# Trainium2 decoder-block kernel: GpSimd adds the MLP's down products to h in three groups, and the first down pair gets two short steps

## The chip, the cores and the metric

One Trainium2 chip, one of its cores. The metric is the device time of one execution in microseconds (us), the median of the runs.

## What is computed

One layer of a decoder, 256 tokens by 2048 channels, everything in float32. After a mixing half (attention, state space, pooling and retention branches) comes the part that the change touches, the MLP, and then a gated embedding and a last norm:

```python
v = rms_norm(h, g_mlp[i])
h = h + jnp.square(jax.nn.relu(v @ w_mlp_up[i])) @ w_mlp_down[i]
h = h + jax.nn.sigmoid(h @ w_ple_gate[i]) * (p[i] @ w_ple_proj[i])
```

`w_mlp_up` is 2048 x 8192, `w_mlp_down` 8192 x 2048.

## The kernel before

**Products in three parts.** TensorE multiplies in float32r. Every float32 operand is split into a high part (ScalarE copies it into an fp32r buffer, `split_hi`, L456) and a low part (VectorE subtracts the high part from the original, `split_lo`, L463). Each product is then three matmuls of 512 columns: high x high, high x low, low x high (`three`, L1032 to L1034).

**Tiles.** Weights come from HBM as tiles of 256 rows by 512 columns (512 KB), loaded by the queue of SyncE (SP) into a ring `raw` of four slots. ScalarE and VectorE split tile t while TensorE works on tile t - 3 (`AHEAD` is 3). A slot is loaded again once VectorE has split its tile (`lo_done`), and its high part is overwritten once TensorE has used it (`tile_used`). A *unit* is 512 output columns over a depth of 2048, 8 tiles.

**The MLP.** It is done in four groups (g = 0 to 3) of 2048 hidden columns. A group has four *pairs* of units: pairs 0 and 1 make the hidden columns (up), pairs 2 and 3 multiply them by the down weights. A pair walks through 16 tile places i = 0 to 15 in `PAIR_ORDER`: steps j = 0 to 5 with both units' tiles side by side (i = 2j, 2j + 1), then j = 6, 7 of the first unit (i = 12, 13) and of the second (i = 14, 15). A full step j takes both tiles with 8 block products of three matmuls, 24 matmuls. A *short step* takes 7 block products, 21 matmuls (Strassen-like, with sums of the weight blocks and sums of the token blocks).

**What a short step needs.** The token sums: for the down side VectorE makes them with four small operations (`token_sums`, L2085 to L2088), of one half in pair 1 at i = 11 (for j = 2) and of the other in pair 2 at i = 5 (for j = 5), ScalarE copies them high and VectorE makes the low part (L2130). And the weight sums, in place of two plain low parts (L463, L463): VectorE makes the low part of the first tile (L2145), the sums `t_raw` (L2150, L2153, L2154), half a low part of the second tile (L2135) and the sums' low parts `t_low` (L2139 twice); ScalarE makes half a high part (L1364) and two copies of the sums (L1369 twice). All of that is done 3 places ahead. A table sets which steps are short: `SHORT = [(2, 5), (2, 5), (5,), (2, 5)]`, by pair, and `SHORT_FIRST = (5,)` for the very first pair. The products of a short step that belong to other output blocks gather in four temporary banks; at i = 12 VectorE combines them into `extra` (L2201 to L2204), which lies on the memory of `t_raw`.

**How a unit ends.** At i = 13 and i = 15 (`UNIT_ENDS`). Up: VectorE writes `relu[c]` = main bank + `extra[c]` (L2214); ScalarE applies relu, scale and square (L1382, L1385). Down: at i = 13 and 14 VectorE adds `extra[c]` to the residual h (L2208), and at the unit's end it adds the main bank to h (L2216).

**Turning the hidden units.** A hidden unit must be transposed before it can be the left operand of the down products. In pairs 1 and 2 VectorE transposes 32 x 32 blocks into a lane (L2100, at i = 0 for the unit c = 0 and i = 3 for c = 1), then GpSimd (8 copies, L1518) and ScalarE (8 copies, L1343) put the blocks in place, back in `relu[c]`; ScalarE makes the high part (L1350, at i = 5 and 9) and VectorE the low part `f_lo` (L2111, at i = 6 and 10). In pair 2 this is late work: TensorE waits at i = 8 of that same pair for the low part of the group's third hidden unit and at i = 12 for that of the fourth:

```python
                    if p == PAIRS // 2 and i in (0, TPU, TPU + TPU // 2):
                        pe.wait_ge(tp_lo, g * NCH + (TP_FF + {0: NCH - 2, TPU: NCH - 1}.get(i, NCH)))
```

**Order.** Every engine has its program written out by hand, in the order in which it stands: `pair_of_units` once for each engine. Group 0 stands before a loop, groups 1 and 2 are a loop on ScalarE and VectorE, group 3 stands after it; on TensorE the loop is groups 1 to 3.

Of the kernel before, what the change touches and what calls it, by code (L numbers as in the profile page):

```python
# [21 lines left out]
ALU = mybir.AluOpType  # L22
# [6 lines left out]
TT = S // P  # L29
# [3 lines left out]
NCH = D // CW  # L33
# [88 lines left out]

PAIRS = NCH
SEVEN = (2, 5)
SHORT = [(2, 5), (2, 5), (5,), (2, 5)]
SHORT_BEFORE = [sum(len(steps) for steps in SHORT[:p]) for p in range(PAIRS)]
SHORT_ALL = sum(len(steps) for steps in SHORT)
SHORT_FIRST = (5,)
# [1 line left out]

def short_steps(g, p):

    return SHORT_FIRST if p == 0 and isinstance(g, int) and g == 0 else SHORT[p]


def short_count(g, p, e, times, plus):

    if isinstance(g, int) and g == 0:
        return times * (sum(len(short_steps(0, q)) for q in range(p)) + e) + plus
    return g * (times * SHORT_ALL) + (times * (SHORT_BEFORE[p] + e - len(SHORT[0]) + len(SHORT_FIRST)) + plus)  # L140
PAIR_ORDER = [(j, c) for j in range(TPU - 2) for c in range(2)] + [(j, c) for c in range(2) for j in (TPU - 2, TPU - 1)]
UNIT_ENDS = [PAIR_ORDER.index((TPU - 1, c)) for c in range(2)]
PAIR_STEPS = 45

LEAD, BETWEEN = TPU - 2, 2

# [26 lines left out]
def hybrid_layer(nc, a, out):  # L173
    ctx = ExitStack()
    with ctx:
# [243 lines left out]
        temps_free = sem("temps_free")  # L419
        relu_done = sem("relu_done")  # L420
        half_in = sem("half_in")
        pair_step = sem("pair_step")

        sg = {n: sem(n) for n in (
# [365 lines left out]
        def _(pe):  # L790
# [305 lines left out]

            for p in range(PAIRS):
                pair_of_units(0, p)
            with pe.Fori(1, NFG) as g:
                for p in range(PAIRS):  # L1100
                    pair_of_units(g, p)
            pe.wait_ge(temps_free, NFG * PAIRS)

            for n in range(NCH):
# [395 lines left out]
        @block.gpsimd  # L1500
        def _(gp):
            gp.memset(z[:, 0, 0:P], 0.0).then_inc(zeros_done, 1)
            gp.memset(minus_half[:, :], -0.5).then_inc(power_set, 1)
            gp.wait_ge(power_set, 1)
            move(gp, J_KV, by_block(kv_t))
            move(gp, J_U5, z_cols(S50))
            gp.wait_ge(sg["cmp_sum"], 1)
            move(gp, J_PL, by_block(x_pad[:, :, PAD:PAD + S]))
            move(gp, J_RQ, z_cols(RQ0))
            move(gp, J_RK, z_cols(RK0))  # L1510
            move(gp, J_PC, pc_t.rearrange("p g t q -> p t g q"), NG)
            for hd in range(NH):
                move_prob(gp, hd)
            move(gp, J_RY, ry.rearrange("p t (k m) -> p t k m", k=4))
            for q in range((NFG + 1) * NCH):
                gp.wait_ge(strips_done, TP_FF + q + 1)
                for i in range(8):
                    ins = gp.tensor_copy(*pair_block(q % 2, i))  # L1518
                ins.then_inc(half_in, 1)
            gp.wait_ge(first_var, 1)  # L1520
            gp.tensor_tensor(rstd[:, 2, 0:1], ssq[:, 2, 0:1], minus_half[:, :], ALU.pow).then_inc(first_rstd, 1)

# [2 lines left out]
        def _(v):  # L1525
# [588 lines left out]
            def pair_of_units(g, p, linked, final=False):  # L2114
# [9 lines left out]
                for i in range(2 * TPU):  # L2124
# [74 lines left out]
                    if i == 12:  # L2199
# [3 lines left out]
                        linked(v.tensor_tensor(extra[:, 1, 1, :], temp_bank(p, 1), extra[:, 0, 1, :], ALU.add))  # L2203
                        linked(v.tensor_tensor(extra[:, 1, 0, :], temp_bank(p, 1), extra[:, 1, 0, :], ALU.add))  # L2204
                        v.sem_inc(temps_free, 1)
                    if i in (13, 14) and not up:
                        c = i - 13
                        linked(v.tensor_tensor(h_part(c), h_part(c), extra[:, c, :, :], ALU.add))  # L2208
                    if i in UNIT_ENDS:
                        c = UNIT_ENDS.index(i)  # L2210
                        group_ready(v, u, jj)
                        m = main_both(p, c).rearrange("p (t n) -> p t n", t=TT)
                        if up:
                            ins = v.tensor_tensor(relu[c].rearrange("p (t n) -> p t n", t=TT), m, extra[:, c, :, :], ALU.add)  # L2214
                        else:
                            ins = v.tensor_tensor(h_part(c), m, h_part(c), ALU.add)  # L2216
                        ins.then_inc(grp_free, 2)
# [213 lines left out]
```

## Time and profile before

| What | Value |
|---|---|
| Time, median of 3 runs (lowest to highest) | 1551.68 us (1551.67 to 1551.78) |
| The profiled execution's own time | 1551.78 us |
| Its span in the profile | 1550.0 us |
| TensorE busy | 1541.4 us (99%), 7105 matmuls |
| VectorE busy | 1269.4 us (82%) |
| ScalarE busy | 955.1 us (62%) |
| GpSimd busy | 287.4 us (19%) |

The span is what the hardware profiler saw of the execution; what lies around it is 1.78 us. The busy time of an engine is the time in which it worked on at least one instruction. Matmuls overlap in the records, so the mean of one is longer than the distance between two.

### The profile page before, as it was taken

To read this page: it belongs to the slowest core of one execution; us is meant where nothing else is said; L and a number is where in the kernel's file an instruction comes from. 1 tells how busy PE (TensorE), PEld (TensorE's weight loads), DVE (VectorE), ACT (ScalarE), POOL (GpSimd) and SP (SyncE) were. 2 spreads that over 40 slices of the span, in tenths; PEclk is the share of its full clock that TensorE was granted. 3 is DMA by queue.
4 is the path that set the end of the run, shared out by engine and by line. 5 is a ranking of instruction groups with operands and counts; after the bars stand their busy time and mean duration, and the time that the engine had idled before them with its cause. 6 is when DMAs were issued, how large, how long until landed. Compare 5 with 4: busy or idle time off the path is not lost.

```text
span 1550.0 us, 20497 instructions
## 1 busy us (share of the span) xinstructions
PE 1541.4 (99%) x7105; PEld 1272.5 (82%) x7105; DVE 1269.4 (82%) x1554; ACT 955.1 (62%) x1308; POOL 287.4 (19%) x407
## 2 busy tenths in 40 slices
PE   9999999999999999999999999999999999999998
PEld 8888887878878888888888888888888888888887
DVE  6679988768999867996689888889879888889965
ACT  6564466655444555666778844776458755776754
POOL 0222276543000000000004200330004200423300
PEclk9999999999999999999999999999999999999999
DMA  9765567565666667876656656565655665556663
GB/s 329 265 198 192 156 206 236 191 214 177 195 215 205 190 230 278 277 248 244 200 192 195 197 193 215 190 207 189 202 204 190 204 212 187 189 195 204 229 199 127
DMA packets 93761, 324.17 MB, mean 209 GB/s; under 512 B 10864, under 2 KB 14448, under 8 KB 93296
## 3 DMA queue, kind: packets, MB, share of 16 engines
q1 hardware_dynamic: 93536, 322.88, 62.7%
q8 instruction: 44, 0.72, 0.2%
q14 instruction: 37, 0.30, 0.1%
q10 hardware_dynamic: 144, 0.26, 0.1%
HBM read 312.62 MB, written 10.49 MB: 208 GB/s over the span
## 4 chain that ended last, share of the span: by engine, by line
PE 99%; ACT 0%; ACTq 0%; issue 0%; POOL 0%; DVE 0%; POOLq 0%
PE ps L480 17%; PE ps L481 17%; PE ps L482 17%; PE ps L1033 15%; PE ps L1032 15%; PE ps L1034 15%; PE ps L811 0%; PE ps L1123 0%; PE ps L1122 0%; PE ps L1124 0%; PE ps L814 0%; PE ps L817 0%; PE ps L895 0%; PE ps L920 0%; PE ps L971 0%; PE ps L795 0%
## 5 line engine op out<-in xcount | busy, mean ns | idle before, releaser
L456 ACT ACTIVATE sb<-sb 128x1024 fp32r<-128x1024 f32 x525 | 551.8, 1058 | 465.4 <-PE ps L482 265.4
L463 DVE TENSOR_TENSOR sb<-sb,sb 128x1024 fp32r<-128x1024 f32 x498 | 609.0, 1234 | 171.9 <-ACT sb L456 163.9
L480 PE MATMUL ps<-sb,sb 128*128 128x512 f32 (+1 forms) x1152 | 448.3, 389 | 0.0
L481 PE MATMUL ps<-sb,sb 128*128 128x512 f32 (+1 forms) x1152 | 445.5, 387 | 0.0
L482 PE MATMUL ps<-sb,sb 128*128 128x512 f32 (+1 forms) x1152 | 445.4, 387 | 0.0
L1032 PE MATMUL ps<-sb,sb 128*128 128x512 f32 x997 | 387.8, 389 | 0.0
L1033 PE MATMUL ps<-sb,sb 128*128 128x512 f32 x997 | 387.8, 389 | 0.0
L1034 PE MATMUL ps<-sb,sb 128*128 128x512 f32 x997 | 387.8, 389 | 0.0
L1518 POOL COPY sb<-sb 32x256 f32<-32x256 f32 x160 | 139.7, 873 | 943.0 <-DVE sb L2100 937.0
L480 PEld LDWEIGHTS ps<-sb,sb 128*128 128x128 f32 x1152 | 216.3, 188 | 49.1 <-issue 4.2
L482 PEld LDWEIGHTS ps<-sb,sb 128*128 128x128 f32 x1152 | 216.3, 188 | 44.2
L481 PEld LDWEIGHTS ps<-sb,sb 128*128 128x128 f32 x1152 | 216.3, 188 | 43.0
L1034 PEld LDWEIGHTS ps<-sb,sb 128*128 128x128 f32 x997 | 187.2, 188 | 38.8
L1032 PEld LDWEIGHTS ps<-sb,sb 128*128 128x128 f32 x997 | 187.2, 188 | 38.8
L1033 PEld LDWEIGHTS ps<-sb,sb 128*128 128x128 f32 x997 | 187.2, 188 | 38.8
L576 POOL COPY sb<-sb 32x256 f32<-32x256 f32 (+1 forms) x112 | 76.0, 679 | 188.8 <-DVE sb L568 184.4
L596 POOL COPY sb<-sb 32x192 f32<-32x192 f32 x128 | 70.7, 552 | 49.2 <-PE ps L924 31.4
L1369 ACT ACTIVATE sb<-sb 128x1024 fp32r<-128x1024 f32 x54 | 57.4, 1062 | 21.1 <-DVEq L2155 13.9
L1343 ACT ACTIVATE sb<-sb 32x256 f32<-32x256 f32 x160 | 66.4, 415 | 4.3 <-DVE sb L2100 2.0
L2139 DVE TENSOR_TENSOR sb<-sb,sb 128x1024 fp32r<-128x1024 f32 x54 | 65.5, 1255 | 0.0
L2145 DVE TENSOR_TENSOR sb<-sb,sb 128x1024 fp32r<-128x1024 f32 x27 | 32.9, 1217 | 31.7 <-ACT sb L456 31.7
L550 ACT ACTIVATE ps<-ps 32x256 f32<-32x256 f32 x144 | 50.5, 351 | 5.5 <-DVE ps L539 3.6
(274 smaller groups left out, 1066.0 us busy)
## 6 DMA issues: line engine op xcount, KB each, us to landing
sb<-in_w_gate SPq DMA_DIRECT2D x128, 512.0 KB, 3.8
sb<-in_w_up SPq DMA_DIRECT2D x128, 512.0 KB, 3.9
sb<-in_w_down SPq DMA_DIRECT2D x128, 512.0 KB, 4.1
sb<-in_w_mix SPq DMA_DIRECT2D x56, 512.0 KB, 4.1
sb<-in_w_branch SPq DMA_DIRECT2D x32, 512.0 KB, 4.7
sb<-in_w_out SPq DMA_DIRECT2D x32, 512.0 KB, 4.2
sb<-in_w_pg SPq DMA_DIRECT2D x32, 512.0 KB, 4.3
gate_mem<-sb SPq DMA_DIRECT2D x16, 512.0 KB, 5.3
```

The costliest lines, as they stand in the source:

```text
L456: act.activation(whi[:, j % RING, :], raw[:, j % RING, :], ACT.Copy).then_inc(hi_done, 1)
L463: eng.tensor_tensor(wlo[:, j % RING, :], raw[:, j % RING, :], whi[:, j % RING, :].bitcast(F32), ALU.subtract).then_inc(lo_done, 1)
L480: pe.matmul(o, xh, w_h, start=first and k == 0, stop=False)
L481: pe.matmul(o, xh, w_l, start=False, stop=False)
L482: mm = pe.matmul(o, xl, w_h, start=False, stop=last and k == TK - 1)
L576: ins = gp.tensor_copy(dst[32 * r:32 * r + 32, :, :, 32 * q:32 * q + 32], lane_strips(n, blocks)[32 * q:32 * q + 32, r])
L596: ins = gp.tensor_copy(dst[32 * r:32 * r + 32, :, 32 * q:32 * q + 32], src[32 * q:32 * q + 32, r])
L1032: pe.matmul(o, xh, w_h, start=start, stop=False)
L1033: pe.matmul(o, xh, w_l, start=False, stop=False)
L1034: return pe.matmul(o, xl, w_h, start=False, stop=stop)
L1343: ins = act.activation(*pair_block(c, m), ACT.Copy)
L1518: ins = gp.tensor_copy(*pair_block(q % 2, i))
```

## The change

Two things change together.

- The table of short steps: pair 2 now has two short steps (j = 2 and 5), but in the last group it keeps one (`SHORT_LAST`). So three full steps become short ones, in groups 0, 1 and 2. TensorE's last group is written out behind its loop, since it differs now.
- In groups 0 to 2 VectorE no longer adds to h. It ends a down unit as it ends an up unit, `relu[c]` = main bank + `extra[c]`, and GpSimd adds `relu[c]` to h (`add_unit`, one operation of 128 x 1024 on two SBUF inputs). GpSimd does its four adds behind the four hidden units' copies of the group. VectorE waits for `h_added` before it overwrites `relu[c]`, in pair 3 and in pair 0 of the next group. Group 3 adds on VectorE as before.

```diff
--- before.py
+++ after.py
@@ -122,7 +122,8 @@
 
 PAIRS = NCH
 SEVEN = (2, 5)
-SHORT = [(2, 5), (2, 5), (5,), (2, 5)]
+SHORT = [(2, 5), (2, 5), (2, 5), (2, 5)]
+SHORT_LAST = (5,)
 SHORT_BEFORE = [sum(len(steps) for steps in SHORT[:p]) for p in range(PAIRS)]
 SHORT_ALL = sum(len(steps) for steps in SHORT)
 SHORT_FIRST = (5,)
@@ -130,17 +131,20 @@
 
 def short_steps(g, p):
 
-    return SHORT_FIRST if p == 0 and isinstance(g, int) and g == 0 else SHORT[p]
+    if isinstance(g, int) and (g, p) == (0, 0):
+        return SHORT_FIRST
+    return SHORT_LAST if isinstance(g, int) and (g, p) == (NFG - 1, 2) else SHORT[p]
 
 
 def short_count(g, p, e, times, plus):
 
-    if isinstance(g, int) and g == 0:
-        return times * (sum(len(short_steps(0, q)) for q in range(p)) + e) + plus
+    if isinstance(g, int):
+        before = [(h, q) for h in range(g + 1) for q in range(0, p if h == g else PAIRS)]
+        return times * (sum(len(short_steps(h, q)) for h, q in before) + e) + plus
     return g * (times * SHORT_ALL) + (times * (SHORT_BEFORE[p] + e - len(SHORT[0]) + len(SHORT_FIRST)) + plus)
 PAIR_ORDER = [(j, c) for j in range(TPU - 2) for c in range(2)] + [(j, c) for c in range(2) for j in (TPU - 2, TPU - 1)]
 UNIT_ENDS = [PAIR_ORDER.index((TPU - 1, c)) for c in range(2)]
-PAIR_STEPS = 45
+PAIR_STEPS = 44
 
 LEAD, BETWEEN = TPU - 2, 2
 
@@ -419,6 +423,7 @@
         temps_free = sem("temps_free")
         relu_done = sem("relu_done")
         half_in = sem("half_in")
+        h_added = sem("h_added")
         pair_step = sem("pair_step")
 
         sg = {n: sem(n) for n in (
@@ -1096,9 +1101,11 @@
 
             for p in range(PAIRS):
                 pair_of_units(0, p)
-            with pe.Fori(1, NFG) as g:
+            with pe.Fori(1, NFG - 1) as g:
                 for p in range(PAIRS):
                     pair_of_units(g, p)
+            for p in range(PAIRS):
+                pair_of_units(NFG - 1, p)
             pe.wait_ge(temps_free, NFG * PAIRS)
 
             for n in range(NCH):
@@ -1512,11 +1519,27 @@
             for hd in range(NH):
                 move_prob(gp, hd)
             move(gp, J_RY, ry.rearrange("p t (k m) -> p t k m", k=4))
-            for q in range((NFG + 1) * NCH):
+            def unit_moves(q):
+
                 gp.wait_ge(strips_done, TP_FF + q + 1)
                 for i in range(8):
                     ins = gp.tensor_copy(*pair_block(q % 2, i))
                 ins.then_inc(half_in, 1)
+
+            def add_unit(g, n):
+
+                gp.wait_ge(grp_free, g * (4 * NCH) + 2 * (G_FF + NCH + n + 1))
+                hc = h[:, :, n * C:(n + 1) * C]
+                gp.tensor_tensor(hc, hc, relu[n % 2].rearrange("p (t n) -> p t n", t=TT), ALU.add).then_inc(h_added, 1)
+
+            for g in range(NFG):
+                for q in range(NCH):
+                    unit_moves(g * NCH + q)
+                if g < NFG - 1:
+                    for n in range(NCH):
+                        add_unit(g, n)
+            for q in range(NCH):
+                unit_moves(NFG * NCH + q)
             gp.wait_ge(first_var, 1)
             gp.tensor_tensor(rstd[:, 2, 0:1], ssq[:, 2, 0:1], minus_half[:, :], ALU.pow).then_inc(first_rstd, 1)
 
@@ -2203,14 +2226,22 @@
                         linked(v.tensor_tensor(extra[:, 1, 1, :], temp_bank(p, 1), extra[:, 0, 1, :], ALU.add))
                         linked(v.tensor_tensor(extra[:, 1, 0, :], temp_bank(p, 1), extra[:, 1, 0, :], ALU.add))
                         v.sem_inc(temps_free, 1)
-                    if i in (13, 14) and not up:
+                    last_group = isinstance(g, int) and g == NFG - 1
+                    onto_h = not up and (last_group)
+                    if i == 13 and p == 2 and last_group:
+                        v.wait_ge(h_added, g * NCH)
+                    if i in (13, 14) and onto_h:
                         c = i - 13
                         linked(v.tensor_tensor(h_part(c), h_part(c), extra[:, c, :, :], ALU.add))
                     if i in UNIT_ENDS:
                         c = UNIT_ENDS.index(i)
                         group_ready(v, u, jj)
                         m = main_both(p, c).rearrange("p (t n) -> p t n", t=TT)
-                        if up:
+                        if not onto_h:
+                            if p == PAIRS - 1:
+                                v.wait_ge(h_added, g * NCH + (c + 1))
+                            if p == 0 and not first_pair:
+                                v.wait_ge(h_added, g * NCH + (c + 1 - NCH // 2))
                             ins = v.tensor_tensor(relu[c].rearrange("p (t n) -> p t n", t=TT), m, extra[:, c, :, :], ALU.add)
                         else:
                             ins = v.tensor_tensor(h_part(c), m, h_part(c), ALU.add)
```

In the new program the same operations stand 5 to 31 lines further down (L463 is L468, L2100 is L2123, L2145 is L2168, L2150 is L2173, L2111 is L2134, L2208 is L2235, L2214 is L2245). In its rows, sb_49 is `raw`, sb_50 and sb_51 the high and low weights, sb_122 `relu`, sb_127 h, sb_130 and sb_131 the sums `t_raw` and `t_low`, sb_133 `extra`.

VectorE at the beginning of pair 2 of group 0, from the transpose at i = 0 to the first two of the four operations of the token sums at i = 5, before:

```order
L2100 STREAM_TRANSPOSE sb_122<-sb_122 128x4x4x32 x2
L463 TENSOR_TENSOR sb_51<-sb_49,sb_50 128x1024 x3
L2100 STREAM_TRANSPOSE sb_141<-sb_122 128x4x4x32 x2
L463 TENSOR_TENSOR sb_51<-sb_49,sb_50 128x1024 x2
L2085 TENSOR_TENSOR sb_137<-sb_122 128x128
L2086 TENSOR_TENSOR sb_137<-sb_122 128x128
```

and with the change:

```order
L2123 STREAM_TRANSPOSE sb_122<-sb_122 128x4x4x32 x2
L2168 TENSOR_TENSOR sb_51<-sb_49,sb_50 128x1024
L2173 TENSOR_TENSOR sb_130<-sb_49 128x1024
L2176 TENSOR_TENSOR sb_130<-sb_130,sb_49 128x512
L2177 TENSOR_TENSOR sb_130<-sb_49,sb_130 128x512
L2158 TENSOR_TENSOR sb_51<-sb_49,sb_50 128x512
L2162 TENSOR_TENSOR sb_131<-sb_130,sb_132 128x1024 x2
L468 TENSOR_TENSOR sb_51<-sb_49,sb_50 128x1024
L2123 STREAM_TRANSPOSE sb_141<-sb_122 128x4x4x32 x2
L468 TENSOR_TENSOR sb_51<-sb_49,sb_50 128x1024 x2
L2108 TENSOR_TENSOR sb_137<-sb_122 128x128
L2109 TENSOR_TENSOR sb_137<-sb_122 128x128
```

In place of two of the three plain low parts between the transposes stand the seven operations of the short step, ahead of the second transpose and of all that follows it in pair 2.

VectorE at the end of pair 2 of group 0, from the last operation on the temporary banks to the first low part of pair 3, before:

```order
L2204 TENSOR_TENSOR sb_133<-ps,sb_133 128x512
L463 TENSOR_TENSOR sb_51<-sb_49,sb_50 128x1024
L2208 TENSOR_TENSOR sb_127<-sb_127,sb_133 128x2x512
L2216 TENSOR_TENSOR sb_127<-ps,sb_127 128x2x512
L463 TENSOR_TENSOR sb_51<-sb_49,sb_50 128x1024
L2208 TENSOR_TENSOR sb_127<-sb_127,sb_133 128x2x512
L463 TENSOR_TENSOR sb_51<-sb_49,sb_50 128x1024
L2216 TENSOR_TENSOR sb_127<-ps,sb_127 128x2x512
L463 TENSOR_TENSOR sb_51<-sb_49,sb_50 128x1024
```

and with the change:

```order
L2227 TENSOR_TENSOR sb_133<-ps,sb_133 128x512
L468 TENSOR_TENSOR sb_51<-sb_49,sb_50 128x1024
L2245 TENSOR_TENSOR sb_122<-ps,sb_133 128x1024
L468 TENSOR_TENSOR sb_51<-sb_49,sb_50 128x1024 x2
L2245 TENSOR_TENSOR sb_122<-ps,sb_133 128x1024
L468 TENSOR_TENSOR sb_51<-sb_49,sb_50 128x1024
```

Both adds of `extra` to h are gone, and the unit's end writes `relu` and no longer h.

GpSimd, the copies of group 0's last two hidden units, the new adds and the first copies of group 1, with the change:

```order
L1526 COPY sb_122<-sb_122 32x2x4x32 x8
L1526 COPY sb_122<-sb_141 32x2x4x32 x8
L1533 ISA
L1533 TENSOR_TENSOR sb_127<-sb_127,sb_122 128x2x512 x4
L1526 COPY sb_122<-sb_122 32x2x4x32 x8
```

Before, the copies of one group were followed by those of the next.

## Rows read from the trace of the kernel before

**Rows 1.** The page: the span, and the busy time of each engine.

```profile
span 1550.0 us, 20497 instructions
...
PE 1541.4 (99%) x7105; PEld 1272.5 (82%) x7105; DVE 1269.4 (82%) x1554; ACT 955.1 (62%) x1308; POOL 287.4 (19%) x407
```

**Rows 2.** Busy time of TensorE (x instructions) in stretches of group 0 and group 3.

```profile
780.00:940.00 160.00, 160.00 (x708) 1.00 0.61 200
...
1290.00:1450.00 160.00, 160.00 (x708) 1.00 0.59 198
```

**Rows 3.** Timeline of TensorE, group 1: first matmuls of pair 1, pair 2, its i = 8 and 12, pair 3.

```profile
988.72 0.39 PE L1032 MATMUL ps<-sb,sb 128*128 128x512 f32 x1
...
1030.88 0.39 PE L1032 MATMUL ps<-sb,sb 128*128 128x512 f32 x1
...
1052.63 0.39 PE L1032 MATMUL ps<-sb,sb 128*128 128x512 f32 x1
...
1062.84 0.39 PE L1032 MATMUL ps<-sb,sb 128*128 128x512 f32 x1
...
1073.71 0.39 PE L1032 MATMUL ps<-sb,sb 128*128 128x512 f32 x1
```

**Rows 4.** Timeline of VectorE in pair 2 of group 1 (start, duration, idle before and releaser).

```profile
1035.38 1.18 DVE L463 TENSOR_TENSOR sb<-sb,sb 128x1024 fp32r<-128x1024 f32 x1
1038.16 1.23 DVE L463 TENSOR_TENSOR sb<-sb,sb 128x1024 fp32r<-128x1024 f32 x1 [1.60 <-ACT sb L456]
1040.33 1.26 DVE L463 TENSOR_TENSOR sb<-sb,sb 128x1024 fp32r<-128x1024 f32 x1 [0.94 <-ACT sb L456]
...
1045.92 1.23 DVE L463 TENSOR_TENSOR sb<-sb,sb 128x1024 fp32r<-128x1024 f32 x1 [1.57 <-ACT sb L456]
1047.06 0.48 DVE L2085 TENSOR_TENSOR sb<-sb 128x128 f32<-128x128 f32 x1
...
1048.66 1.22 DVE L463 TENSOR_TENSOR sb<-sb,sb 128x1024 fp32r<-128x1024 f32 x1
1049.79 1.22 DVE L2111 TENSOR_TENSOR sb<-sb,sb 128x1024 fp32r<-128x1024 f32 x1
...
1051.80 1.23 DVE L2145 TENSOR_TENSOR sb<-sb,sb 128x1024 fp32r<-128x1024 f32 x1 [0.19 <-ACT sb L456]
...
1061.24 1.22 DVE L2111 TENSOR_TENSOR sb<-sb,sb 128x1024 fp32r<-128x1024 f32 x1
```

**Rows 5.** The same in pair 1 of group 1, which has two short steps already.

```profile
992.92 1.18 DVE L2145 TENSOR_TENSOR sb<-sb,sb 128x1024 fp32r<-128x1024 f32 x1
994.03 1.42 DVE L2150 TENSOR_TENSOR sb<-sb 128x1024 f32<-128x1024 f32 x1
...
1004.80 1.22 DVE L463 TENSOR_TENSOR sb<-sb,sb 128x1024 fp32r<-128x1024 f32 x1 [0.17 <-ACT sb L456]
...
1007.84 1.42 DVE L2111 TENSOR_TENSOR sb<-sb,sb 128x1024 fp32r<-128x1024 f32 x1
```

**Rows 6.** GpSimd's copies L1518: three in 1044.5:1045.4, three in 998.5:1000, two of the eights.

```profile
L1518 POOL COPY sb<-sb x3: 393/395/1302, 1043.3 to 1045.1; 32x256 f32<-32x256 f32 x3
...
L1518 POOL COPY sb<-sb x3: 763/1292/1295, 997.8 to 999.9; 32x256 f32<-32x256 f32 x3
...
1003.59 9.56 POOL L1518 COPY sb<-sb 32x256 f32<-32x256 f32 x8 [2.35 <-DVE sb L2100]
...
1162.38 8.20 POOL L1518 COPY sb<-sb 32x256 f32<-32x256 f32 x8 [114.11 <-DVE sb L2100]
```

**Rows 7.** Timeline of VectorE from the end of pair 2 into pair 3 of group 1.

```profile
1068.87 1.22 DVE L2208 TENSOR_TENSOR sb<-sb,sb 128x1024 f32<-128x1024 f32 x1
1070.19 1.23 DVE L2216 TENSOR_TENSOR sb<-ps,sb 128x1024 f32<-128x1024 f32 x1
...
1080.97 0.69 DVE L2154 TENSOR_TENSOR sb<-sb,sb 128x512 f32<-128x512 f32 x1
...
1093.37 1.23 DVE L2145 TENSOR_TENSOR sb<-sb,sb 128x1024 fp32r<-128x1024 f32 x1 [3.76 <-ACT sb L456]
```

## The prediction

> **What bounds the kernel now.** I read the page first. TensorE is busy for 1541.4 of a span of 1550.0 us, VectorE for 82%, GpSimd for 19% [rows 1]. The list of waits gave TensorE none in the MLP, and the windows agree: 160 us hold 160.00 us of TensorE and 708 matmuls in group 0, written out, as in group 3, in the loop [rows 2]. So a matmul of the MLP takes 160/708 = 0.226 us, the clock stays at its upper level (granted 1.00), and writing TensorE's last group out costs nothing. The timeline of TensorE says the same: pair 1 lasts 1030.88 - 988.72 = 42.16 us for 186 matmuls, pair 2 lasts 1073.71 - 1030.88 = 42.83 us for 189 [rows 3], 0.2267 us each. Work taken off TensorE is thus worth its full time, if nothing new makes TensorE wait. What could is VectorE, so I read its timeline against the two points at which TensorE asks for something finished in the same pair, i = 8 and i = 12 of pair 2.
>
> **The matmuls that go.** Three short steps more, each 3 matmuls less: 9 x 0.2267 = **-2.04 us**.
>
> **What VectorE has to finish in pair 2.** I count from the pair's first matmul (1030.88). TensorE reaches i = 8 at 1052.63 = 21.75 and i = 12 at 1062.84 = 31.96 [rows 3]. The low part that i = 8 wants (first L2111) is done at 1049.79 + 1.22 = 1051.01 = 20.13, that for i = 12 (second L2111) at 1061.24 + 1.22 = 1062.46 = 31.58 [rows 4]. The margins are 1.62 and only 0.38 us. The short step makes TensorE arrive 0.68 us earlier at both: 21.07 and 31.28. So the second margin is gone even if VectorE loses nothing.
>
> **What VectorE loses ahead of i = 8.** Nearest row: pair 1, which has the short step at j = 2 already, with the same transposes and copies beside it. There VectorE starts on the short step at 992.92, which is 4.20 after the pair's first matmul, and its fifth low part of the pair starts at 1004.80, 16.08 after it [rows 3, 5]. In pair 2 that place is 1035.38, 4.50 after the first matmul [rows 4], 0.30 later, since a low part of token sums stands ahead. 16.08 + 0.30 = 16.38, and the 0.17 idle there [rows 5] I leave in, since ScalarE shifts too. Then come one low part, 1.14; the token sums, which pair 1 has not here, 1048.66 - 1047.06 = 1.60 [rows 4]; the next low part and L2111. Are these two slowed by GpSimd? In pair 1 its copies for the second transpose run from 1003.59 for 9.56 us [rows 6], past this point (14.9 to 24.4 after the pair's start), and in that company an operation with two SBUF inputs takes 1.42 where it takes 1.22 alone (L2111 and L2150 in [rows 5], L2111 in [rows 4]). I take the slower case for both: 1.34 and 1.42. L2111 is done at 16.38 + 1.14 + 1.60 + 1.34 + 1.42 = 21.88, and 21.48 if both run alone. TensorE waits at i = 8 from 21.07, some 0.8 us.
>
> **From i = 8 to i = 12.** VectorE takes 1062.46 - 1051.01 = 11.45 us from one low part to the next, less 0.19 of waiting for ScalarE [rows 4], 11.26. TensorE takes 1062.84 - 1052.63 = 10.21 [rows 3]. So a wait at i = 8 isn't the end of it: VectorE is done at 21.88 + 11.26 = 33.14, against 31.28. Both waits together are 1.86, say **1.9 us in each of three groups, +5.7 us**. Bounds: VectorE loses nothing, L2111 at 20.13 as now: 20.13 + 11.26 - 31.28 = 0.1; or GpSimd's longer copies slow five operations more behind it by 0.2 each: 2.9. I take 1.9, which is nearest to the row of pair 1.
>
> **VectorE's adds that go.** Twelve L2208, each 1070.19 - 1068.87 = 1.32 us of VectorE's time [rows 7]. They stand at i = 13 and 14, behind the tight places, and pair 3 has 3.76 us of idle anyway [rows 7]: worth nothing. The unit's end itself (L2216, now L2245) stays one operation from PSUM.
>
> **GpSimd's adds.** Twelve of 128 x 1024. No row shows one. Lower bound: four copies of 256 columns alone, 4 x 0.39 = 1.6 us; upper: four in VectorE's company, 4 x 1.30 = 5.2 us [rows 6]. I take 2.3 us, nearer to the lower since one operation queues once and not four times. GpSimd has 114.11 us idle from one group to the next [rows 6], so its next copies aren't late. Its adds begin when a unit ends, VectorE overwrites that `relu` 40 us later, and the last group's first h operation is a whole group away: the waits for `h_added` cost nothing. But VectorE pays. A copy of 0.39 grows to 1.30 beside VectorE and pushes VectorE by 0.2 [rows 5, 6], so the two take turns, and an add of 2.3 us may hold VectorE for some 2.1. In pair 3 the last sum of the first short step ends at 1080.97 + 0.69 = 1081.66 [rows 7], and TensorE wants it at 1073.71 + 4 x 2.72 = 1084.59 [rows 3]: 2.9 us of margin, 5.6 with the two L2208 gone. Two holds of 2.1 fit. Cost nothing; without that cover, see the second rival. The Trainium skill ("SBUF — State Buffer", SBUF: two separate sides) says that GpSimd and a VectorE operation with two SBUF inputs lock each other out for the whole instruction; by its rule twelve holds would be added to VectorE where twelve L2208 leave, the direction of the rows. The price of the add it gives only for 2048 columns (4497 ns, "GPSIMD Engine Reference", 3.1), half of which is close to what I took.
>
> **Queues.** SP loads a slot once VectorE has split it; the short step delays tiles 8 and 9 of pair 2 by a few us, as it does in pair 1, where TensorE doesn't wait. ScalarE has the same additions as in pair 1.
>
> **The sum.** -2.04 + 5.7 = **+3.66 us** on the profiled execution's 1551.78, 1555.4; the median is 0.1 lower: **1555.3 us**, slower by 0.24%. About 0.2% (3.1 us) is what a measurement of this kernel can tell from no change.
>
> **The rivals.**
> - *Hidden (not slower).* VectorE's additional work for the short step is 4.9 us: from L2145 to the second L2111 are 9.44 us, less two low parts of 1.14 are 7.16 for a short step, less two more for the full step it replaces [rows 4]. Its idle time ahead of i = 8 is 1.60 + 0.94 + 1.57 = 4.1 us [rows 4]. Were this idle really usable, L2111 would be done at 20.13 + 0.8 = 20.9 or before. It decides below 20.4, where the waits sum to less than the 0.68 saved: 1549.9 to 1551.7, say 1550.5. For it: the sums nearly balance. Against: pair 1, where the same idle exists and L2111 still ends at 20.5 without the token sums.
> - *GpSimd's adds hold VectorE too long (much slower).* By the turns of [rows 5, 6] a hold above 2.8 us (5.6 / 2) makes TensorE wait at the first short step of pair 3 and again in the next group's pair 0. At 5.0 us that is 2 x 5.0 - 5.6 = 4.4 us at six places, +26: 1581; at 3.3 it is +6, 1561. For it: the upper bound, 5.2. Against: one operation has one turn to wait. This is also where the skill's lock rule would lead if the add were as long as my upper bound.
> - *The relief of VectorE reaches further* than I think and the pairs' starts, tight for it, get better: there is no TensorE wait to remove [rows 2], so nothing beyond -2.04 comes from it.
>
> **How the numbers follow.** Waits in pair 2 as reckoned: 0.70, from 1552.5 (1 us per group) to 1558.3 (2.9). Of it 0.43 lies above +3.1 us and 0.27 below. Hidden: 0.14, within 0.2%. Adds too long: 0.13, slower. Faster by over 0.2% needs 3.1 us where 2.04 is all there is: 0.03, for what I don't see. So faster 0.03, same 0.41, slower 0.56. The range, 1550.2 to 1559.0, takes the first case, most of the second and the mildest of the third; on its own the forecast's case is 1552.5 to 1558.3.
>
> **What would show it.** Right: 7096 matmuls; in groups 0 to 2 TensorE idle at i = 8 and i = 12 of pair 2, released by the L2111's new line (L2134), about 0.8 and 1.1 us; none in group 3; the adds about 2.3 us. Wrong: no idle time of TensorE there; or idle at the first short step of pair 3, which is the adds; or L2134 done before 20.4 us of the pair.

## The result, and the profile after

| | before | after |
|---|---|---|
| Time, median of 8 runs each | 1551.78 us (1551.57 to 1552.23) | 1556.65 us (1556.26 to 1556.98) |
| Ratio, 95% interval | | 1.003 (1.002 to 1.0041) |
| The profiled execution's own time | 1551.78 us | 1556.28 us |
| Its span | 1550.0 us | 1554.5 us |

The kernel became 4.87 us slower by the medians, 0.31%, and 4.5 us slower by the profiled executions. The page after (span, and busy time of each engine), to be held against [rows 1]:

```profile
span 1554.5 us, 20442 instructions
...
PE 1541.0 (99%) x7096; PEld 1269.7 (82%) x7096; DVE 1283.1 (83%) x1557; ACT 959.5 (62%) x1314; POOL 338.7 (22%) x419
```

TensorE has nine matmuls fewer and is busy for only 0.4 us less, while the span is 4.5 us longer. Busy shares say nothing of why: VectorE goes from 82% to 83%. The list of waits does (PE waiting for a line of another engine: us in total, times, longest):

```profile
PE ps L1037 <- DVE sb L2134: 4.9, 6, 1.0
PE ps L800 <- POOL sb L1509: 1.0, 1, 1.0
```

The second line lies ahead of the MLP and was there before. The first is new, six waits for the low part of a hidden unit. The timeline of TensorE places them, two in pair 2 of each of groups 0 to 2, at i = 8 and i = 12 (start, duration, in brackets the idle time before and its releaser); the row at 1031.90 is the first matmul of pair 2 in group 1:

```profile
883.36 0.50 PE L1037 MATMUL ps<-sb,sb 128*128 128x512 f32 x1 [0.73 <-DVE sb L2134]
...
894.41 0.50 PE L1037 MATMUL ps<-sb,sb 128*128 128x512 f32 x1 [0.55 <-DVE sb L2134]
...
1031.90 0.39 PE L1037 MATMUL ps<-sb,sb 128*128 128x512 f32 x1
...
1054.08 0.49 PE L1037 MATMUL ps<-sb,sb 128*128 128x512 f32 x1 [0.93 <-DVE sb L2134]
...
1065.43 0.49 PE L1037 MATMUL ps<-sb,sb 128*128 128x512 f32 x1 [0.85 <-DVE sb L2134]
```

A bracket is less than what a wait costs, since matmuls overlap in the records. The cost is read from starts: how much further the waiting matmul stands from the one before it than the usual 0.2267 us, and the same for the next one, which is 0.10 to 0.11 late too. That makes 0.89 + 0.11 and 0.71 + 0.10 in group 0, 1.10 + 0.10 and 1.01 + 0.10 in group 1, and 1.12 + 0.10 and 1.01 + 0.10 in group 2: **6.45 us**. Less the 2.04 us of the nine matmuls that is 4.41 us of the span's 4.5. (The few matmuls that follow stand some 0.23 us apart in place of 0.2267, 0.2 us in all, and the MLP begins 0.17 us earlier than before, at 776.39 against 776.56.) Group 3 has no such wait, and no other matmul of the MLP stands apart. I use this sum, the *extra distance*, for every kernel below.

VectorE in the same pair, against [rows 4] and [rows 5]:

```profile
1036.40 1.18 DVE L2168 TENSOR_TENSOR sb<-sb,sb 128x1024 fp32r<-128x1024 f32 x1
1037.50 1.42 DVE L2173 TENSOR_TENSOR sb<-sb 128x1024 f32<-128x1024 f32 x1
...
1048.30 1.23 DVE L468 TENSOR_TENSOR sb<-sb,sb 128x1024 fp32r<-128x1024 f32 x1 [0.17 <-ACT sb L461]
1049.44 0.48 DVE L2108 TENSOR_TENSOR sb<-sb 128x128 f32<-128x128 f32 x1
...
1051.16 1.44 DVE L468 TENSOR_TENSOR sb<-sb,sb 128x1024 fp32r<-128x1024 f32 x1
1052.52 1.41 DVE L2134 TENSOR_TENSOR sb<-sb,sb 128x1024 fp32r<-128x1024 f32 x1
...
1064.08 1.22 DVE L2134 TENSOR_TENSOR sb<-sb,sb 128x1024 fp32r<-128x1024 f32 x1
```

The two idle stretches of 0.94 and 1.60 us between the transposes [rows 4] are gone, filled by the short step. The first L2134 is done at 1052.52 + 1.41 = 1053.93, the second at 1065.30: 22.03 and 33.40 us after the pair's first matmul. Each of TensorE's two waits ends 0.13 to 0.15 us behind that. Between the pair's first L2168 and the first L2134 VectorE now waits only 0.17 us for ScalarE (0.15 and 0.33 us more go to waits for its own results), where 4.4 us of such waiting stood before.

GpSimd, the end of group 1 (its copies, then three of its four adds):

```profile
1047.09 7.11 POOL L1526 COPY sb<-sb 32x256 f32<-32x256 f32 x8 [2.35 <-DVE sb L2123]
1073.01 3.31 POOL L1533 TENSOR_TENSOR sb<-sb,sb 128x1024 f32<-128x1024 f32 x1 [18.82 <-DVE sb L2245]
1078.61 3.32 POOL L1533 TENSOR_TENSOR sb<-sb,sb 128x1024 f32<-128x1024 f32 x1 [2.30 <-DVE sb L2245]
...
1120.36 2.40 POOL L1533 TENSOR_TENSOR sb<-sb,sb 128x1024 f32<-128x1024 f32 x1 [2.30 <-DVE sb L2245]
```

and VectorE beside the first two of them, against [rows 7]:

```profile
1075.03 2.37 DVE L468 TENSOR_TENSOR sb<-sb,sb 128x1024 fp32r<-128x1024 f32 x1 [0.97 <-ACT sb L461]
...
1080.47 2.55 DVE L2168 TENSOR_TENSOR sb<-sb,sb 128x1024 fp32r<-128x1024 f32 x1 [0.80 <-ACT sb L461]
...
1085.03 0.69 DVE L2177 TENSOR_TENSOR sb<-sb,sb 128x512 f32<-128x512 f32 x1
```

An add takes 2.40 us by itself and 3.3 beside VectorE, and each of these two stretches one VectorE operation, from 1.22 to 2.37 and 2.55. The last sum of pair 3's first short step is ready at 1085.72. Pair 3 begins at 1076.45 here, so TensorE wants it at 1076.45 + 4 x 2.72 = 1087.33: a margin of 1.6 us is left, and nothing waits.

### The profile page after: what moved, and what is told of

It is laid out like the page before. It is cut to its first block, busy times and chain, and to the rows that moved or that the text cites. A ratio compares the mean times of both kernels' runs of the same rounds, so it can differ in the third digit from the quotient of the medians.

```text
span 1554.5 us, 20442 instructions
## 1 busy us (share of the span) xinstructions
PE 1541.0 (99%) x7096; PEld 1269.7 (82%) x7096; DVE 1283.1 (83%) x1557; ACT 959.5 (62%) x1314; POOL 338.7 (22%) x419
## 4 chain that ended last, share of the span: by engine, by line
PE 87%; DVE 7%; issue 3%; ACT 3%; DMA 0%; DVEq 0%; ACTq 0%; POOL 0%; SPq 0%; POOLq 0%
PE ps L485 17%; PE ps L486 17%; PE ps L487 17%; PE ps L1037 10%; PE ps L1039 10%; PE ps L1038 10%; DVE sb L468 2%; ACT sb L1350 1%; ACT sb L461 1%; DVE sb L2173 1%; DVE sb L2168 1%; PE ps L816 0%; PE ps L1130 0%; PE ps L1129 0%; PE ps L1131 0%
## 5 line engine op out<-in xcount | busy, mean ns | idle before, releaser
L468 DVE TENSOR_TENSOR sb<-sb,sb 128x1024 fp32r<-128x1024 f32 x492 | 608.0, 1248 | 167.0 <-ACT sb L461 158.4
L1526 POOL COPY sb<-sb 32x256 f32<-32x256 f32 x160 | 151.5, 947 | 727.4 <-DVE sb L2123 721.4
L1533 POOL TENSOR_TENSOR sb<-sb,sb 128x1024 f32<-128x1024 f32 x12 | 38.9, 3240 | 169.6 <-DVE sb L2245 169.6
L2162 DVE TENSOR_TENSOR sb<-sb,sb 128x1024 fp32r<-128x1024 f32 x60 | 73.8, 1270 | 0.0
L2168 DVE TENSOR_TENSOR sb<-sb,sb 128x1024 fp32r<-128x1024 f32 x30 | 42.0, 1401 | 24.4 <-ACT sb L461 24.4
```

The lines of the kernel that those rows point to most:

```text
L468: eng.tensor_tensor(wlo[:, j % RING, :], raw[:, j % RING, :], whi[:, j % RING, :].bitcast(F32), ALU.subtract).then_inc(lo_done, 1)
L2162: v.tensor_tensor(t_low[:, 2 * b:2 * b + 2, :], t_raw[:, 2 * b:2 * b + 2, :], t_high[:, 2 * b:2 * b + 2, :].bitcast(F32), ALU.subtract).th ...
```

## The experiments

The theory: the short step pushes VectorE in pair 2 past two due times of TensorE, and the adds to h cost nothing. The rivals: GpSimd's adds are what slows it; or the order of VectorE's work does, more than its amount; or the place of the token sums alone.

All ten kernels ran beside the kernel before, in three sets. "Extra distance" is the sum over the MLP, as above; less the 2.04 us of the nine matmuls it should give the time lost.

| kernel | median, us (range, runs) | ratio to before (95%) | less before, us | extra distance, us |
|---|---|---|---|---|
| short steps alone | 1556.27 (1556.14 to 1556.86, 7) | 1.0028 (1.0017 to 1.0039) | +4.39 | 6.47 |
| GpSimd's adds alone | 1551.92 (1551.43 to 1552.60, 11) | 1.0000 (0.9991 to 1.0009) | +0.04 | 0 |
| low parts first | 1553.00 (1552.74 to 1553.67, 11) | 1.0007 (0.9998 to 1.0016) | +1.12 | 3.02 |
| low parts first, own wait filled | 1551.81 (1551.41 to 1552.46, 11) | 1.0001 (0.9991 to 1.0010) | -0.07 | 1.81 |
| token sums later | 1558.50 (1558.06 to 1558.93, 5) | 1.0044 (1.0030 to 1.0057) | +6.72 | 8.06 |
| one sum for four | 1555.15 (1554.73 to 1555.51, 11) | 1.0021 (1.0012 to 1.0030) | +3.37 | 5.15 |
| each add twice | 1568.11 (1567.87 to 1568.66, 4) | 1.0106 (1.0090 to 1.0121) | +16.33 | 17.54 |
| token sums twice | 1560.78 (1559.73 to 1561.31, 5) | 1.0058 (1.0044 to 1.0072) | +9.00 | 10.71 |
| all together | 1550.45 (1550.13 to 1551.04, 11) | 0.9992 (0.9983 to 1.0001) | -1.41 | 0.56 |
| all together, VectorE adds | 1550.54 (1550.36 to 1551.22, 11) | 0.9992 (0.9983 to 1.0001) | -1.32 | 0.56 |

The extra distance leaves out the slightly wider spacing of the matmuls that follow a wait (less than 0.5 us in every kernel).

The kernel before took 1551.88 us beside the first four, 1551.78 beside the next four and 1551.86 beside the last two (medians of 29, 15 and 21 runs).

**1. The short steps alone.** From the changed kernel, the adds go back to VectorE:

```diff
-                    onto_h = not up and (last_group)
+                    onto_h = not up
...
-                if g < NFG - 1:
-                    for n in range(NCH):
-                        add_unit(g, n)
```

(and the waits for `h_added` go with them.)

> Short steps alone: the new table of short steps, but VectorE adds to h as in the kernel before, and GpSimd adds nothing. Theory A (VectorE's work for the short step in pair 2 makes the two low parts late that TensorE wants at i = 8 and 12): the same two waits per group as with the whole change, about 1.1 us each, so +4.5 to +5 us against before. Theory B (GpSimd's adds hold VectorE and make it late): without them the waits go and only the nine matmuls saved are left, -2.0 us. Theory C (TensorE's written-out last group costs): stays, as in A, but without waits in pair 2.

Measured: +4.39 us. The list of waits names the same six, with the line's number in this kernel:

```profile
PE ps L1037 <- DVE sb L2131: 4.9, 6, 1.0
```

The whole loss is there without any add on GpSimd. (4.39 against the change's 4.87 is no relief by the adds: the extra distances are 6.47 and 6.45.)

**2. GpSimd's adds alone.** The table of short steps as before, the adds on GpSimd:

```diff
-SHORT = [(2, 5), (2, 5), (2, 5), (2, 5)]
+SHORT = [(2, 5), (2, 5), (5,), (2, 5)]
```

> GpSimd's adds alone: the table of short steps as in the kernel before, adds to h by GpSimd in three groups. Theory A: no wait of TensorE, 0 us against before (within 0.5). Theory B: +4 to +7 us. Theory C: some us, since TensorE's last group is written out here too.

Measured: +0.04 us, and no TensorE wait in the MLP. TensorE's last group is written out in this kernel too, so that costs nothing either. That the adds moved at all is seen in the page (x12, 39.8 us, 3314 ns each):

```profile
L1533 POOL TENSOR_TENSOR sb<-sb,sb 128x1024 f32<-128x1024 f32 x12 | 39.8, 3314 | 178.1 <-DVE sb L2245 178.1
```

So the loss lies in one half of the change, and the other half alone costs nothing.

**3. The low parts first.** The amount of VectorE's work stays, but at i = 6 and 10 of pair 2 the hidden unit's low part is made ahead of the weight tile's:

```diff
+                    if p == 2 and i in (6, 10):
+                        c = int(i == 10)
+                        k = 4 * (2 + c)
+                        unit_lo(g * NCH + (TP_FF + 2) + c, c, f_lo[:, k:k + 4, :], f_hi[:, k:k + 4, :])
...
-                        if i in (6, 10):
+                        if i in (6, 10) and p != 2:
```

> The whole change, but in pair 2 VectorE makes the hidden units' low parts (i = 6 and 10) ahead of the weight tile's low part of the same place, not behind it. Theory A: both come one low part (1.1 to 1.3 us) earlier, the wait at i = 8 goes, and of the waits of a group 0.4 to 1.0 us are left: +0.5 to +1.5 us against before. Theory B or C: the order of these two changes nothing, +4.9 us.

Measured: +1.12 us, 3.7 less than the change (3.4 less in extra distance), and the waits shrink to these:

```profile
PE ps L1037 <- DVE sb L2134: 1.1, 3, 0.4
...
PE ps L1037 <- DVEq L2183: 0.4, 2, 0.2
```

Most of the loss was work standing ahead of an urgent operation that could stand behind it. What is left is in part a new, small wait, for a short step's sums.

**4. Low parts first, and VectorE's wait for its own sum filled.** In every short step VectorE waits for the end of its first weight sums before it makes the next one from them. These first sums need no high part, so they go ahead of the tile's low part, which then stands in that wait:

```diff
-                        v.wait_ge(hi_done, u * TPU + (jj + AHEAD + 1))
-                        v.tensor_tensor(wlo[:, s, :], raw[:, s, :], whi[:, s, :].bitcast(F32), ALU.subtract)
...
+                        first_two = linked(v.tensor_tensor(t_raw[:, 0:2, :], ..., ALU.subtract), True)
+                        v.wait_ge(hi_done, u * TPU + (jj + AHEAD + 1))
+                        v.tensor_tensor(wlo[:, s, :], raw[:, s, :], whi[:, s, :].bitcast(F32), ALU.subtract)
+                        first_two()
```

(`linked(..., True)` hands back its wait, which `first_two()` then makes.)

> As e3_lowfirst, and in every short step VectorE makes the first two weight sums ahead of the tile's low part, so that the wait for their end is filled with that low part (some 0.25 us less of VectorE's time per short step). Theory A: two short steps ahead of i = 12 give 0.5 us back per group: -0.5 to +0.5 us against before. Theory B or C: +4.9 us.

Measured: -0.07 us against before, 1.19 less than the experiment before it, with 1.81 us of extra distance in place of 3.02 (again 1.2 less). The second short step of pair 2 in group 1, the sum that waited, in the experiment before:

```profile
1056.27 0.69 DVE L2180 TENSOR_TENSOR sb<-sb,sb 128x512 f32<-128x512 f32 x1 [0.15 <-DVE sb L2177]
```

and in this one:

```profile
1055.23 0.68 DVE L2184 TENSOR_TENSOR sb<-sb,sb 128x512 f32<-128x512 f32 x1
```

From the step's first operation to this one pass 2.27 us (from 1052.96) in place of 2.50 (from 1053.77), and the first short step of the pair gains the same 0.23. In neither kernel did VectorE wait for ScalarE at these steps in pair 2, so it is the wait between VectorE's own operations that is filled. The change as a whole, with VectorE's order mended, is worth nothing in either direction here.

**5. The token sums later.** One place later on both engines, i = 6 in place of 5 on VectorE, behind the first hidden low part:

```diff
-                        if i == (11 if p == 1 else 5):
+                        if i == (11 if p == 1 else 6):
```

> The whole change, but in pair 2 the token sums stand behind the first hidden low part (i = 6 in place of i = 5, and their own high and low parts one place later). Theory A1 (VectorE is behind on the whole way to i = 12, what counts is the sum of its work ahead of that): the wait at i = 8 goes or nearly, the one at i = 12 grows by the same, total as with the change or somewhat worse, +4.5 to +6.5 us against before. Theory A2 (each wait has its own cause, and the token sums that pair 1 lacks cause the first): the wait at i = 8 goes and the other stays, +1 to +2 us.

Measured: +6.72 us, worse than the change by 1.9 and a little above what was expected. The wait at i = 8 is gone, but the one at i = 12 grows from 1.01 to 1.74 (extra distance in groups 1 and 2; 1.68 in group 0), small ones appear between them, and group 3, which had no wait, gets one of 0.59 + 0.11 at i = 12. The timeline of TensorE, i = 12 in group 1:

```profile
1066.55 0.49 PE L1037 MATMUL ps<-sb,sb 128*128 128x512 f32 x1 [1.59 <-DVE sb L2134]
```

Taking the work out from ahead of the first due time doesn't help where it still stands ahead of the second. It even costs, since VectorE now idles where the token sums stood:

```profile
1051.01 1.23 DVE L468 TENSOR_TENSOR sb<-sb,sb 128x1024 fp32r<-128x1024 f32 x1 [0.67 <-ACT sb L461]
```

The extra distances explain 6.0 of the 6.7 us. From its first to its last matmul the MLP takes 684.12 us for 677.73 before, 6.4 us more, and it begins 0.27 us later (776.82 for 776.56).

**6. One sum for four.** In pair 2 one operation of 512 elements takes the place of the four small ones, so the token sums of j = 5 aren't computed:

```diff
+                            if p == 2:
+                                k0 = TK * SEVEN[1] % 4
+                                v.tensor_tensor(dn_raw[:, 1].rearrange("p a b -> p (a b)"), ...,
+                                                ALU.add).then_inc(dn_sums, 1)
```

> The whole change, but the token sums of pair 2 are one operation of 512 columns that adds a block to itself, in place of four operations of 128 (this leaves the second set of token sums out of the computation). VectorE loses 0.6 to 0.8 us there in place of 1.6. Theory A1: the waits of a group shrink by some 0.5 to 1 us in all, +2 to +3.5 us against before. Theory B (GpSimd's adds): +4.8 us.

Measured: +3.37 us. The three waits at i = 8 have nearly gone, and the three at i = 12 grow (in extra distance 1.45 for 1.01 in groups 1 and 2, 1.32 for 0.71 in group 0):

```profile
PE ps L1037 <- DVE sb L2134: 3.7, 3, 1.3
```

VectorE saves 0.92 us per group ahead of i = 8 (0.80 from the sum to the next low part, in place of 1.72), but only half of it reaches i = 12. The token sums are thus part of the cause (1.5 us of 4.9 by the medians, 1.3 by the extra distance), not the cause.

**7. Each add twice.** GpSimd does every add two times, one behind the other, so the down products of groups 0 to 2 enter h twice:

```diff
+                gp.tensor_tensor(hc, hc, relu[n % 2].rearrange("p (t n) -> p t n", t=TT), ALU.add).then_inc(h_step, 1)
+                gp.wait_ge(h_step, g * NCH + n + 1)
```

> The whole change, but GpSimd does each of its twelve adds twice, one after the other (the down products are thus added to h twice in groups 0 to 2). Theory A: the waits at i = 8 and 12 of pair 2 stay as they are; new ones come at the first short step of pair 3 and of the next pair 0, since each additional add holds VectorE for some 2.2 us where the last margin is about 1.6 us: +12 to +20 us against before, and the lowest dose (one add) fits below the margin. If the adds don't hold VectorE at all: +4.8 us.

Measured: +16.33 us. Beside the six waits of the change stand six new ones, at the first short step of pair 3 and of the next group's pair 0:

```profile
PE ps L1038 <- DVEq L2182: 9.4, 6, 1.8
PE ps L1038 <- DVE sb L2137: 5.0, 6, 1.0
```

VectorE while GpSimd's second pair of adds runs from 1083.56 to 1090.28:

```profile
1084.60 3.42 DVE L2171 TENSOR_TENSOR sb<-sb,sb 128x1024 fp32r<-128x1024 f32 x1
1087.94 3.42 DVE L2176 TENSOR_TENSOR sb<-sb 128x1024 f32<-128x1024 f32 x1
```

One add lengthens one VectorE operation from 1.22 to 3.42: a hold of 2.2 us, nearly the add's own 2.40, and the two engines take turns. So the second rival's mechanism is real and its place is where the prediction put it; the changed kernel stays 1.6 us short of it. The new waits are 1.46 to 1.96 us each in extra distance, 1.7 on average, and not 4.4 - 1.6 = 2.8, and a part of the two more holds went into the 0.80 us in which VectorE waited for ScalarE ahead of this short step in the changed kernel; the row at 1084.60 has no such wait. By the Trainium skill ("SBUF — State Buffer", SBUF: two separate sides) whichever of the two starts first keeps the other out for its whole instruction; these rows agree.

**8. The token sums twice.** They are made two times in pair 2:

```diff
+                            if p == 2:
+                                linked(token_sums(linked, dn_raw[:, p - 1], x, TK * SEVEN[p - 1] % 4))
```

> The whole change, but the token sums of pair 2 are made twice, the same values. Doubles a suspected cost: 1.1 to 1.7 us more of VectorE's time per group (in four groups) ahead of i = 8. Theory A1: nothing is left to hide it in groups 0 to 2, so +3.5 to +5 us beside the change there, and about +1 in group 3, whose margin is 0.4 us: +8 to +11 us against before. Theory B: no change, +4.8 us.

Measured: +9.00 us, 4.1 more than the change. In group 1 the token sums take 3.33 us (1050.57 to 1053.90) in place of 1.72 (1049.44 to 1051.16), 1.61 more. But GpSimd's copies end at 1053.52 here, ahead of the next low part and L2134, which take 1.22 each and no longer 1.44 and 1.41. So the wait at i = 8 grows by 1.2, from 1.10 to 2.29, and the one at i = 12 shrinks from 1.01 to 0.81. Group 3, which had no wait, gets one of 0.53 + 0.11 at i = 12. In group 2 a stretch of lower clock costs 1.6 us and takes the place of the wait at i = 12 (1.01 + 0.10 in the changed kernel); the last section tells of it. A term taken away (experiment 6) and the same term added again (here) both move the time the way the theory says.

**9. All together.** The fourth experiment, with two steps more: the token sums stand at i = 5 ahead of the weight tile's low part, where VectorE idles; and of each hidden unit in pair 2 GpSimd copies seven blocks and ScalarE nine, so that GpSimd is out of VectorE's way sooner (in group 1 its second copies end at 1050.94, in the fourth experiment at 1052.51):

```diff
-                for i in range(8):
+                for i in range(7 if q < NFG * NCH and q % NCH > 1 else 8):
...
-                            act_blocks(0, range(12, 16)).then_inc(tp_in, 1)
+                            act_blocks(0, [7] * (p == 2) + list(range(12, 16))).then_inc(tp_in, 1)
```

> As e7_fill, and in pair 2 the token sums stand ahead of the weight tile's low part at i = 5, and one of GpSimd's eight copies of each unit is ScalarE's. It makes VectorE's way to i = 12 shorter by some 0.5 us more. Theory A: 0.0 to 0.4 us of waits left per group, of the 2.04 us of nine matmuls 1 to 2 are kept: -1 to -2 us against before. If the ends of the waits were set elsewhere (ScalarE, which gets more to do): 0 us or more.

Measured: -1.41 us. The interval of the ratio just takes in 1, though the runs (1550.13 to 1551.04) lie all below those of before (1551.38 to 1552.32). The second low part of VectorE and the matmul that wants it, in group 1:

```profile
1060.59 1.22 DVE L2137 TENSOR_TENSOR sb<-sb,sb 128x1024 fp32r<-128x1024 f32 x1
```

```profile
1061.93 0.49 PE L1037 MATMUL ps<-sb,sb 128*128 128x512 f32 x1
```

It is ready at 1061.81, and TensorE starts 0.12 behind that, 0.18 later than it would unhindered. That, and 0.10 for the matmul after it, in two groups, is all that is left of the waits: -2.04 + 0.56 = -1.5 us. What each of the two new steps gives wasn't measured by itself.

**10. The same with the adds on VectorE.** The ninth with the edit of the first.

> As e9_best, but the adds to h are VectorE's, as in the kernel before. Theory A: VectorE's time at the end of a down pair is off the path, so GpSimd's adds bring nothing: the same time as e9_best within 0.5 us. If the relief of VectorE by GpSimd counts here: 1 us or more slower than e9_best.

Measured: -1.32 us, 0.09 from the ninth. Here too, where TensorE's waits are nearly gone, it doesn't matter for the time which engine adds to h.

## Why the prediction was right

Slower by 0.24% was forecast, by 0.31% it is; the mechanism and its places are those that were named. The term of the waits was too small, and in pair 3 two errors cancelled.

- *The matmuls that go*, -2.04 us: 7096 of them now, and the ninth experiment, in which the waits are nearly gone, gets 1.41 us of it with 0.56 of extra distance left. Right.
- *What VectorE loses ahead of i = 8.* The low part was to be done 21.88 us after the pair's first matmul; it is at 22.03. Of the 0.15, 0.12 are the token sums, 1.72 us beside GpSimd's copies where I took 1.60. The row of pair 1 was the right one to start from: the next low part took 1.36 from start to start and L2134 1.41, for 1.34 and 1.42 forecast.
- *From i = 8 to i = 12.* 33.14 forecast, 33.40 measured: 0.15 of it from before, 0.11 in the stretch itself.
- *Both waits, 1.9 us a group, +5.7.* Measured 6.45 in extra distance. What a group loses in all is set at i = 12, where VectorE's second low part comes last; what the wait at i = 8 costs is part of that and doesn't add to it. Pair 2 of group 1 lasts 1076.45 - 1031.90 = 44.55 us for 42.16 of unhindered matmuls: 2.39 for the 1.86 of the forecast. Of the 0.53 between, 0.26 are VectorE (33.40 for 33.14), 0.13 pass from its end to TensorE's start, and 0.14 is the restart behind it; the last two I hadn't reckoned. Groups 1 and 2 are alike (2.39 and 2.41). Group 0 loses only 1.87, since VectorE is done there at 32.97, and TensorE starts 0.05 behind it. So group 0 hides a part of what the forecast was short by. The three groups make 6.67, the 6.45 and the slightly wider spacing behind the waits.
- *VectorE's adds that go* and *GpSimd's adds*, worth nothing and costing nothing: +0.04 us alone, 0.09 between the last two kernels. The add was put at 2.3 us and the hold at 2.1; they are 2.40 and 2.2. The margin in pair 3 was reckoned at 5.6 less two holds of 2.1, so 1.4; it is 1.6, and that is luck. The two L2208 that go free nothing there, since VectorE waits for ScalarE ahead of the short step even with them (pair 3 of group 1; first the kernel before, then the short steps alone):

```profile
1077.73 1.23 DVE L2145 TENSOR_TENSOR sb<-sb,sb 128x1024 fp32r<-128x1024 f32 x1 [0.43 <-ACT sb L456]
```

```profile
1081.06 1.23 DVE L2165 TENSOR_TENSOR sb<-sb,sb 128x1024 fp32r<-128x1024 f32 x1 [0.33 <-ACT sb L461]
...
1084.30 0.69 DVE L2174 TENSOR_TENSOR sb<-sb,sb 128x512 f32<-128x512 f32 x1
```

The last sum is ready 7.95 us after the pair's first matmul in both (1081.66 - 1073.71 and 1084.99 - 1077.04), and VectorE comes to the step 0.43 and 0.33 us before ScalarE lets it start, so less work ahead of it can't make the sum earlier. With the adds on GpSimd it is 9.27 (1085.72 - 1076.45): the margin without any hold was 2.9 us and not 5.6, and the two holds together took 1.3 us of it and not 4.2. For the first part of each hold fell into time in which VectorE waited for ScalarE anyway (the [0.97] and [0.80] of the rows beside GpSimd's adds). By the prediction's own numbers for the hold, and the true margin, TensorE would have waited in pair 3.
- *Queues*, nothing: no wait of TensorE for a tile or for ScalarE appears in the MLP, and the six waits all name L2134.
- *TensorE's last group written out*, nothing: its windows after read as [rows 2] did, with 80 us holding 355 matmuls.

```profile
780.00:880.00 100.00, 100.00 (x443) 1.00 0.62 194
...
1290.00:1370.00 80.00, 80.00 (x355) 1.00 0.61 197
```

- *The sum.* +3.66 forecast, -2.04 + 6.45 = +4.41 by the extra distance, +4.5 in the span. The medians are 4.87 apart; the 0.37 between lies in how the profiled execution after stands to its own median (1556.28 to 1556.65).
- *Hidden*, the first rival, is refuted: it needed the low part before 20.4 us, and it came at 22.03. The idle time that it counted on is real, and it was used. (It is 4.4 us and not 4.1; one idle stretch of 0.32, at 1043.12, was left out.) All but 0.17 of it went, against 4.9 of new work, and the 0.6 between would have fitted into the first margin, 0.94 with the short step. What the rival didn't reckon is that the operations ahead of i = 8 take longer in the company of GpSimd's copies, as they do in pair 1: L2134 is 1.90 us later than before, of which 0.6 is this difference and 1.3, an estimate by subtraction, that slowing. With the order mended (experiment 4) the time is that of before, 1551.81, just above the 1549.9 to 1551.7 that the rival gave; experiment 9 lies at its 1550.5.
- *GpSimd's adds hold VectorE too long*: its mechanism and place are shown by the seventh experiment, and no TensorE wait comes of one add of 2.40 us. Its price was too high: two pairs of holds of 2.2 us should, by its formula, have given 8.8 - 5.6 = 3.2 us at each of six places, and gave some 1.7. The formula has both errors told above, the cover of 5.6 and holds counted in full.

## What to carry to other kernels

When an engine off the critical path gets work added, reckon its time against each due time of the engine that waits, one after the other; busy shares (82 to 83% here) say nothing. Before counting work that leaves such an engine as margin, look whether it waits for somebody else there anyway. Start from a row of a place that already does the new work in the same company. And before giving up such an edit, look whether less urgent operations stand ahead of the one that is waited for: nearly the same work in another order turned a loss of 4.4 to 4.9 us into none, and with two steps more into a gain of 1.4 us, which the interval just fails to tell from none.

## What the runs showed of the hardware

- TensorE starts again slowly: at all six waits of the changed kernel the first matmul is recorded with 0.49 or 0.50 us in place of 0.39, and the next stands 0.10 to 0.11 us further on than usual. Only the restart of the last wait of a group adds to the time here.
- The part of a GpSimd hold that falls into time in which VectorE waits for another engine costs VectorE nothing: an add of 2.40 us held VectorE for 2.2 us where VectorE had work at hand (seventh experiment), and stretched its operation by 1.15 and 1.33 where it had been waiting for ScalarE.
- After one wait the clock fell. With the token sums twice, group 2 has a wait of 2.33 us (extra distance) that ends at 1228.45. The windows around it (us from the start, time, TensorE busy, matmuls, granted clock, DMA share, GB/s):

```profile
1222.00:1226.00 4.00, 4.00 (x19) 1.00 0.75 228
1228.50:1229.90 1.40, 1.40 (x6) 0.85 0.83 246
1229.90:1232.90 3.00, 3.00 (x9) 0.50 0.13 51
1233.00:1237.00 4.00, 4.00 (x19) 1.00 0.65 232
```

The granted clock is 0.50 there, the lower level (1.2 GHz of 2.4), the matmuls stand 0.43 us apart in place of 0.227, and the stretch costs 0.18 + 7 x 0.2 + 0.03 = 1.6 us on top of the wait. It isn't all lost: TensorE comes that much later to i = 12 and finds its operand ready for 0.9 us, where it waits for 0.81 + 0.10 us in group 1. The nearly equal wait of 2.29 us in group 1 of the same execution has no such stretch. What tells the two apart stays open.
- The waits of group 0 are shorter than those of groups 1 and 2 (0.89 and 0.71 against 1.10 and 1.01) with the same operations. In the kernel before, too, VectorE's two low parts are ready at 20.20 and 31.52 us of the pair in groups 0 and 3 and at 20.13 to 20.14 and 31.58 to 31.59 in groups 1 and 2, which stand in VectorE's loop. What in the loop makes the difference no run separates.
